# Two spare places in SBUF for expert weights, copied on by GpSimd, for experts 1 to 7

## The chip, the cores and the metric

One core of a Trainium2 chip runs the program. The metric is the device time of one execution in microseconds (us), of which less is better. Each kernel is timed as the median of several executions.

## What is computed

One decoder layer on 256 tokens of width 1024, all in float32. A mixing part (two kinds of attention, gates and an output projection) comes first. Then comes a mixture of 32 experts, of which each token takes four:

```python
logits = (xf @ w_router + b_router).astype(jnp.float32)
top_val, top_idx = lax.top_k(logits, TOP_K)           # TOP_K = 4 of 32
top_w = jax.nn.softmax(top_val, axis=-1)
...
hu = x_pad[toks] @ w_up[e] + b_up[e]                  # 1024 x 2048
return clamped_swiglu(hu) @ w_down[e] + b_down[e]     # 1024 x 1024
```

Every expert's weights are read once: 8 MB of w_up and 4 MB of w_down. The weights of 32 experts are 384 MB of the 465 MB that the program moves.

## The kernel before

**The ring.** All large weights pass through one ring in SBUF of `RING = 6` slots of 2 MB (128 partitions x 4096 float32). A list `front` holds the chunks of the mixing part in the order of their use; the experts follow it. An expert takes the six slots exactly once: four pairs of w_up (`up_load`, line 551, slots `NF` to `NF + 3`; a pair is the weights of two of the eight 128-row blocks kk) and two halves of w_down (`down_load`, line 555, slots `NF + 4` and `NF + 5`). A transfer into a slot waits until TensorE has read what lay in it.

**The order of the experts.** Expert 0 of the weights is always the first. The others are sorted on the chip by their number of tokens, and a constant table (`rank_at`, line 155: `ranks[1 + (3 * r + 5) % (E - 1)] = r + 2`) gives the place of each rank. Its first entry puts the largest of them (rank 2, r = 0) at place 6, the next at 9, 12 and so on. The order is written to `order_i` at line 1693 and announced by the semaphore `order_ready`. "Expert e" below is the e-th of this order.

**Classes.** An expert's count of tokens gives one of seven classes (`PASSES`). In class 0, with up to 32 tokens, four column blocks of the weights run side by side in the TensorE array; a larger class takes more matmuls for the same weights. The class decides how long TensorE needs for an expert, while the transfer is always 12 MB. From class 4 on, part of the sums in PSUM is set aside in `kept`, which lies in `xn`.

**SyncE (SP)** issues the weight transfers in a loop over the experts (line 564 on). Each issue waits for what frees its slot. For w_up pairs 0 to 2 that is `up_used`, which TensorE raises by one for each of the first six blocks kk of an expert. For pair 3 it is `up_full`, raised to 8 per expert when the up matmuls are done. For the two halves of w_down they are `dn_used` (3 per expert) and `dn_full` (4 per expert). SP takes its issues in order: a wait holds back all that stand behind it.

**TensorE** works through one expert after the other (line 935 on): the gate and token selection matrices (L947, in large classes L891), the bias (L964), the up matmuls (L972), which wait for `up_pair[j]` of each pair, the gathering of the next expert's tokens (L900), the transposes (L1009), the down matmuls (L1049), which wait for `dn_half[j]`, and the sum into PSUM by tokens (L1067). DVE and ScalarE apply the clamped SwiGLU between the two products and take results out of PSUM. GpSimd (POOL) has no part in the kernel.

**Memory.** Besides the ring there are `x_res`, `hT`, `ybT`, `silu_rep` and `area`, whose parts `xn` and `arena` are used for one thing after another. `region(at, shape)` is a view of the arena.

Of the kernel before, what the change touches and what calls it, by code (L numbers as in the profile page):

```python
# [21 lines left out]
ds = bass.ds  # L22

P = 128
D = 1024
KT = D // P
T = 256
TT = T // P
# [11 lines left out]
E = 32  # L40
TOPK = 4
F = 1024
FT = F // P
# [4 lines left out]
CW = 512  # L48
DQ = D // 4
RING = 6  # L50

# [21 lines left out]
MAX_U, MAX_T, MAX_D = 8, 4, 4  # L75
TRI = 384
# [118 lines left out]
def layer_kernel(nc, a, out):  # L195
    ctx = ExitStack()
    with ctx:
        def sb(name, width, dt=F32, rows=P):
            return ctx.enter_context(nc.sbuf_tensor(name, [rows, width], dt))

        def sem(name):
            return ctx.enter_context(nc.semaphore(name))
# [2 lines left out]
        ring = sb("ring", RING * KT * CW)  # L205
        cst = sb("cst", C_W)
        x_res = sb("x_res", TT * D)
        hT = sb("hT", KT * T)
        area = sb("area", TT * D + 14848)
        yaT = sb("yaT", 2 * T)  # L210
        ybT = sb("ybT", 4 * T)
        grow = sb("grow", D)
        late = sb("late", LATE_W)
        silu_rep = sb("silu_rep", KT * 32)
        mod = sb("mod", 48)
        small = sb("small", 96)
        rope = sb("rope", 6 * TT * HALF)
# [2 lines left out]
        order_i = sb("order_i", 2 * (E + 1), I32)  # L220

        xn = area[:, 0:TT * D]
        arena = area[:, TT * D:]

        cols = cst[:, C_COLS:C_COLS + R_N]
        bup, b_down_sb = late[:, 0:CW], late[:, CW:CW + DQ]
# [7 lines left out]
        def slot(g):  # L234
            s = g % RING
            return ring[:, s * KT * CW:(s + 1) * KT * CW]
# [9 lines left out]
        def region(at, shape):  # L246
            n = int(np.prod(shape))
            v = arena[:, at:at + n]
            if len(shape) == 2:
                v = v.rearrange("p (x y) -> p x y", x=shape[0])  # L250
            elif len(shape) == 3:
                v = v.rearrange("p (x y z) -> p x y z", x=shape[0], y=shape[1])
            return v
# [3 lines left out]
        vtok = region(3072, (TT, DIL_W + SB_W))  # L257
        qkT = region(5632, (12, T))
        sbT = region(8704, (8, T))
        gates = region(10752, (16, T))  # L260
        sbw = region(10752, (10, TRI))
        prob = xn[:, 0:NG * P + NG * T]

        def sb_weight(h):
# [12 lines left out]
        def dil_weight(i, g):  # L277
# [9 lines left out]
        hid = region(4096, (2, F))  # L287
        hidT = region(6144, (2, F))
        Y = hid
        S = region(10240, (TT, T))  # L290
        Sg = region(10752, (2, TT * P))
        GT = region(11264, (2, T))
        xw = region(11776, (8, T))
        pick = yaT[:, :].rearrange("p (c m) -> p c m", c=4)
        lg = region(13824, (8, TT * E))
        posm = region(14336, (TT, E + 1))
        gate = region(14336 + 2 * (E + 1), (TT, E + 1))
        top = region(14336 + 4 * (E + 1), (TT, 8))
        posm2 = region(14336 + 4 * (E + 1) + 16, (TT, E + 1))
        posm64 = region(0, (TT, E + 1))  # L300
        gT = region(14592, (T,))
        gate4 = region(11776, (TT, P))
        lpT = region(10240, (T,))

        ada_sums = [grow[:, 0:CW], grow[:, CW:D]] + [region(i * CW, (CW,)) for i in (0, 1, 2, 3, 8, 9)]
        row2 = region(4096, (D,))
# [36 lines left out]
        up_full, dn_full, dn_read, ht_full, ht_read, gt_full, gt_read, xg_full, xg_read = map(sem, (  # L343
            "up_full", "dn_full", "dn_read", "ht_full", "ht_read", "gt_full", "gt_read",
            "xg_full", "xg_read"))
        ada_sum, sum_zero, ld_bias = map(sem, ("ada_sum", "sum_zero", "ld_bias"))
        ld_gain = [sem("ld_gain1"), sem("ld_gain2")]
        up_pair = [sem(f"up_pair{i}") for i in range(KT // 2)]
        dn_half = [sem(f"dn_half{i}") for i in range(2)]
        up_used, dn_used = sem("up_used"), sem("dn_used")  # L350
        xe_full, xe_read = sem("xe_full"), sem("xe_read")
        spilled, restored = sem("spilled"), sem("restored")
        chain = sem("chain")
# [41 lines left out]
        NF = len(front)  # L395


        un = Units(bank_full, bank_free)
# [48 lines left out]
        for name, unit in [(f"adaq{q}", f"ar{q}") for q in range(QUARTERS)] + [("sbq", "sbq1"), ("sbk", "sbk1"),  # L447
# [3 lines left out]
            b, n = un.place[unit]  # L451
# [12 lines left out]
        def expert_at(eng, e):  # L464

            return eng.value_load(order_i[0:1, ds(e, 1)], min_val=0, max_val=E - 1)
# [57 lines left out]
        block = ctx.enter_context(nc.Block())  # L524


        @block.sync
        def _(sp):

            sp.dma_start(cst[:, 0:C_FIRST], a["cst"][:, 0:C_FIRST]).then_inc(ld_cst, 16)  # L530
            sp.dma_start(x3[:, 1, :], a["x"][0][P:T, :]).then_inc(ld_x[1], 16)

            def sbq_load(q):
                g = where["sbq"]
                done = sbq_part[q] if q < QUARTERS - 1 else slot_full[g % RING]
                ks = slice(2 * q, 2 * q + 2)
                sp.dma_start(chunk(g)[:, ks, :], front[g][0][:, ks, :]).then_inc(done, 16)

            for g, (src, kt, width) in enumerate(front):
                if names[g] == "sbq":  # L540
                    continue
                if g >= RING:
                    sp.wait_ge(*released[names[g - RING]])
                sp.dma_start(chunk(g, width, kt), src).then_inc(slot_full[g % RING], 16)
                for q in range(QUARTERS):
                    if names[g] == f"adaq{q}":
                        sbq_load(q)

            def up_load(e, j):
                src = a["w_up"][ds(e, 1), j, :, :]  # L550
                sp.dma_start(slot(NF + j), src.rearrange("e p n -> p (e n)")).then_inc(up_pair[j], 16)

            def down_load(e, j):
                src = a["w_down"][ds(e, 1), j, :, :]
                sp.dma_start(slot(NF + 4 + j), src.rearrange("e p n -> p (e n)")).then_inc(dn_half[j], 16)

            for j in range(KT // 2):
                sp.wait_ge(*released[names[NF + j - RING]])
                up_load(0, j)
            for j in range(2):  # L560
                sp.wait_ge(*released[names[NF + 4 + j - RING]])
                down_load(0, j)
            sp.wait_ge(order_ready, 1)
            with sp.Fori(1, E) as e:
                number = expert_at(sp, e)
                for j in range(KT // 2):
                    if j < KT // 2 - 1:
                        sp.wait_ge(up_used, (KT - 2) * e - (KT - 2) + 2 * j + 2)
                    else:
                        sp.wait_ge(up_full, MAX_U * e)  # L570
                    up_load(number, j)
                for j in range(2):
                    if j == 0:
                        sp.wait_ge(dn_used, (FT // 2 - 1) * e - (FT // 2 - 1) + 2)
                    else:
                        sp.wait_ge(dn_full, MAX_D * e)
                    down_load(number, j)
            for tt in range(TT):
                sp.wait_ge(out_ready, 2 * (tt + 1))
                sp.dma_start(out[0, tt * P:(tt + 1) * P, :], xn3[:, tt, :]).then_inc(stored, 16)  # L580
            sp.wait_ge(stored, 16 * TT)


        @block.tensor
# [712 lines left out]
        def _(v):  # L1297
            n_chain = [0]

            def link(ins):  # L1300

                n_chain[0] += 1
                ins.then_inc(chain, 1)
                v.wait_ge(chain, n_chain[0])
# [13 lines left out]
            for tt in range(TT):  # L1318
                ins = v.tensor_scalar(xn3[:, tt, :], x3[:, tt, :], small[:, 18 + tt:19 + tt], None, ALU.mult)
# [11 lines left out]
            n = TT * HALF  # L1331
            link(v.tensor_copy(small[:, 20:22], pos_i[:, :]))
            ang, turns, arg = rope[:, 0:n], rope[:, n:2 * n], rope[:, 2 * n:4 * n]
            for tt in range(TT):
                ins = v.tensor_scalar(ang[:, tt * HALF:(tt + 1) * HALF], cst[:, C_FREQ:C_FREQ + HALF],
                                      small[:, 20 + tt:21 + tt], None, ALU.mult)
# [3 lines left out]
            for q, (quarter, add) in enumerate(((0.0, 0.0), (0.25, float(np.pi / 2)))):  # L1340
                to = arg[:, q * n:(q + 1) * n]
# [22 lines left out]
            for q in range(QUARTERS):  # L1364
# [4 lines left out]
                ins = v.tensor_tensor(of, ps[un.bank(unit)][:, 0:4].rearrange("p (a k) -> p a k", a=2), bias, ALU.add)  # L1369
# [5 lines left out]
                for i in range(2):  # L1375
                    k = lo + i
                    ins = v.tensor_scalar(hT3[:, k, :], ps[un.bank(f"hT{q}")][:, i * T:(i + 1) * T],
                                          small[:, 64 + k:65 + k], mod[:, k:k + 1], ALU.mult, ALU.add)
# [89 lines left out]
            for i in range(SLOTS):  # L1468
                if i > 0:
                    for g in range(NG):  # L1470
                        un.wait_read(v, f"pT{i - 1}{g}")
                c = C_MASK
                un.wait_full(v, f"s{i}0")
                ins = v.tensor_tensor_reduce(out=prob[:, 0:TRI], in0=ps[2][:, 0:TRI], in1=cst[:, c:c + TRI],
                                             scale=1.0, scalar=-3e38, op0=ALU.add, op1=ALU.max,
                                             accum_out=small[:, 24:25])
                ins.then_inc(bank_free[2], 1)
                un.wait_full(v, f"s{i}1")
                ins = v.tensor_tensor_reduce(out=prob[:, TRI:TRI + 2 * T], in0=ps[3][:, :],
                                             in1=cst[:, c + TRI:c + TRI + 2 * T], scale=1.0, scalar=-3e38,  # L1480
                                             op0=ALU.add, op1=ALU.max, accum_out=small[:, 30:31])
# [29 lines left out]
            for m in range(KT):  # L1511
# [3 lines left out]
                ins = v.tensor_tensor(brw[:, 2 * (m % 2) + 1, :], b[:, T:2 * T], gates[:, KT + m, :], ALU.mult)  # L1515
                ins.then_inc(bank_free[un.bank(f"br{m}")], 1)
                un.wait_read(v, f"br{m}")
                ins = v.tensor_tensor(merged[:, m, :], brw[:, 2 * (m % 2), :], brw[:, 2 * (m % 2) + 1, :], ALU.add)
# [24 lines left out]
                                ALU.mult).then_inc(lmod_ready, 1)  # L1543

            logit_scale()
            link(v.memset(arena[:, 14336:14336 + 4 * (E + 1)], 0.0))
            link(v.memset(posm2, 0.0))
            link(v.memset(posm64, 0.0))
            v.wait_ge(ld_bias, 32)
# [311 lines left out]
```

## Time and profile before

| what | before |
|---|---|
| median of 3 executions | 1293.12 us (1292.77 to 1293.68) |
| the profiled execution | 1292.38 us |
| its span in the profile | 1290.2 us |
| TensorE busy | 1123.2 us, 87% |
| DVE, ScalarE, GpSimd busy | 24%, 24%, 0% |
| moved by transfers | 464.89 MB, mean 360 GB/s |
| chain that ended last | TensorE 58%, transfers 37% |

The profiled execution is one run of the same program with the hardware profiler. The page cuts its span into 40 slices of 32.3 us. The chain is followed back from the last instruction, at each step to what released it. PE is TensorE, DVE is VectorE, ACT is ScalarE, SP is SyncE; SPq is SP issuing transfers. "DMA share" is the mean busy share of the 16 DMA engines. `L972` is line 972 of the kernel. A name such as `ring<-in_w_up` gives what is written and what is read.

### The profile page before, as it was taken

To read this page: it belongs to the slowest core of one execution; us is meant where nothing else is said; L and a number is where in the kernel's file an instruction comes from. 1 tells how busy PE (TensorE), PEld (TensorE's weight loads), DVE (VectorE), ACT (ScalarE), POOL (GpSimd) and SP (SyncE) were. 2 spreads that over 40 slices of the span, in tenths; PEclk is the share of its full clock that TensorE was granted. 3 is DMA by queue.
4 is the path that set the end of the run, shared out by engine and by line. 5 is a ranking of instruction groups with operands and counts; after the bars stand their busy time and mean duration, and the time that the engine had idled before them with its cause. 6 is when DMAs were issued, how large, how long until landed. Compare 5 with 4: busy or idle time off the path is not lost.

```text
span 1290.2 us, 20882 instructions
## 1 busy us (share of the span) xinstructions
PE 1123.2 (87%) x7942; PEld 569.1 (44%) x7943; DVE 316.0 (24%) x802; ACT 314.2 (24%) x589; POOL 0.2 (0%) x4
## 2 busy tenths in 40 slices
PE   6999999998998669988988989979978688687785
PEld 4745788753444233443343443433433334233332
DVE  3045463462221110312121211212111112111112
ACT  2145422032222221112122221222222122222213
POOL 0000000000000000000000000000000000000000
PEclk9999999998999889989999999999999899899898
DMA  9932664553899999469999999999999999999995
GB/s 381 428 130 98 275 279 186 216 217 151 315 419 428 428 428 370 177 240 429 426 429 428 429 428 428 429 428 430 427 430 429 429 427 428 430 427 429 429 429 249
DMA packets 33740, 464.89 MB, mean 360 GB/s; under 512 B 4002, under 2 KB 4130, under 8 KB 5540
## 3 DMA queue, kind: packets, MB, share of 16 engines
q1 hardware_dynamic: 32688, 460.98, 85.4%
q10 hardware_dynamic: 1012, 3.34, 0.7%
q8 instruction: 30, 0.49, 0.2%
q14 instruction: 10, 0.08, 0.0%
HBM read 463.25 MB, written 1.05 MB: 360 GB/s over the span
## 4 chain that ended last, share of the span: by engine, by line
PE 58%; DMA 37%; DVE 3%; issue 1%; SPq 0%; ACT 0%; DVEq 0%; ACTq 0%
DMA ring<-in_w_up 33%; PE psum L972 20%; PE psum L595 17%; PE psum L1049 8%; DMA ring<-in_w_down 3%; PE psum L900 3%; PE psum L964 2%; PE psum L1067 2%; DMA ring<-in_ada_quarters 1%; PE psum L661 1%; DVE area L1754 1%; PE psum L601 1%; PE psum L947 1%; DVE area L1725 0%; PE psum L891 0%
## 5 line engine op out<-in xcount | busy, mean ns | idle before, releaser
L972 PE MATMUL psum<-ring,area 128*32 128x512 f32 (+2 forms) x2432 | 391.3, 632 | 77.9 <-DMA ring<-in_w_up 77.9
L972 PEld LDWEIGHTS psum<-ring,area 128*32 128x32 f32 (+2 forms) x2432 | 107.3, 122 | 352.0 <-issue 228.7
L1049 PE MATMUL psum<-ring,area 128*32 128x256 f32 (+2 forms) x2080 | 191.3, 419 | 23.6 <-DVE area L1739 14.8
L900 PEld LDWEIGHTS psum<-area,x_res 128*128 128x128 f32 x1056 | 124.5, 196 | 33.8 <-issue 33.8
L900 PE MATMUL psum<-area,x_res 128*128 128x128 f32 x1056 | 131.2, 283 | 1.7 <-DVE area L1634 1.7
L1049 PEld LDWEIGHTS psum<-ring,area 128*32 128x32 f32 (+2 forms) x2080 | 75.9, 115 | 128.4 <-issue 66.3
L1260 ACT ACTIVATE area<-area 128x256 f32<-128x256 f32 x51 | 21.3, 417 | 420.5 <-DVE area L1714 420.5
L1714 DVE TENSOR_SCALAR area<-psum 128x256 f32<-128x256 f32 x51 | 21.7, 425 | 405.6 <-PE psum L972 405.6
L1219 ACT ACTIVATE area<-psum,mod,small 128x128 f32<-128x128 f32 (+1 forms) x272 | 101.7, 455 | 58.2 <-PE psum L900 55.1
L1248 ACT ACT_TABLE_LOAD x32 | 41.1, 1283 | 281.9 <-PE psum L947 281.9
L595 PE MATMUL psum<-ring,hT 128*128 128x512 f32 (+1 forms) x192 | 77.5, 559 | 0.0
L595 PE MATMUL psum<-hT,ring 128*128 128x256 f32 x320 | 71.1, 381 | 0.0
L1067 PE MATMUL psum<-area 32*128 32x256 f32 (+2 forms) x608 | 54.2, 397 | 18.8 <-DVE area L1754 18.8
L1754 DVE COPY area<-psum 128x256 f32<-128x256 f32 (+1 forms) x39 | 19.2, 506 | 202.7 <-PE psum L1049 202.7
L595 PEld LDWEIGHTS psum<-hT,ring 128*128 128x128 f32 x320 | 60.1, 190 | 9.3 <-issue 1.3
L964 PE MATMUL psum<-late,yaT 128*32 128x512 f32 (+2 forms) x304 | 55.9, 638 | 0.0
L1067 PEld LDWEIGHTS psum<-area 32*128 32x128 f32 (+2 forms) x608 | 37.1, 185 | 40.5 <-DVE area L1754 36.2
L595 PEld LDWEIGHTS psum<-ring,hT 128*128 128x128 f32 x192 | 35.8, 190 | 35.9 <-issue 35.0
L1101 ACT ACTIVATE area<-psum 128x512 f32<-128x512 f32 (+2 forms) x44 | 22.8, 566 | 100.2 <-PE psum L595 90.3
L1634 DVE TENSOR_SCALAR area<-cst,area,small 128x256 f32<-128x256 f32 x66 | 24.3, 411 | 83.7 <-issue 83.7
L1260 ACT ACT_TABLE_LOAD x32 | 41.1, 1283 | 0.6
L1395 DVE SCALAR_TENSOR_TENSOR area<-ring,small,area 128x512 f32<-128x512 f32 x44 | 33.1, 752 | 4.0 <-issue 2.5
(201 smaller groups left out, 632.9 us busy)
## 6 DMA issues: line engine op xcount, KB each, us to landing
ring<-in_w_up SPq DMA_DIRECT2D x128, 2048.0 KB, 22.2
ring<-in_w_down SPq DMA_DIRECT2D x64, 2048.0 KB, 22.5
ring<-in_w_in SPq DMA_DIRECT2D x10, 2048.0 KB, 16.0
ring<-in_ada_w SPq DMA_DIRECT2D x8, 2048.0 KB, 13.1
ring<-in_ada_quarters SPq DMA_DIRECT2D x4, 2048.0 KB, 18.0
ring<-in_w_out SPq DMA_DIRECT2D x2, 2048.0 KB, 10.0
ring<-in_w_in SPq DMA_DIRECT2D x4, 512.0 KB, 18.7
ring<-in_w_branch_b SPq DMA_DIRECT2D x1, 2048.0 KB, 9.3
```

The lines of the kernel that those rows point to most:

```text
L595: ins = pe.matmul(s[0], s[1], s[2], start=s[3], stop=s[4], skip_group_check=True)
L900: ins = pe.matmul(ps[banks[i]][:, kk % 4 * P:(kk % 4 + 1) * P], x3[:, tt, kk * P:(kk + 1) * P], S[:, tt, 0:P], start=(tt == 0 and kk % 4 = ...
L964: pe.matmul(ps[b][g * P // G:(g + 1) * P // G, 0:w], pick[:, c0 // CW, 0:P // G], bup[:, c0 % CW:c0 % CW + w], start=True, stop=False, ski ...
L972: ins = pe.matmul(ps[b][g * P // G:(g + 1) * P // G, 0:w], XT[:, kk, t0:t0 + P // G], wt[:, c0:c0 + w], start=False, stop=kk == KT - 1, sk ...
L1049: ins = pe.matmul(ps[b][g * M:(g + 1) * M, 0:w], hidT[:, p, q * P + of * M:q * P + (of + 1) * M], down_weights(kk)[:, g * W + d * CW:g * W ...
L1067: ins = pe.matmul(acc4[:, g * 4 // G + q, tt, :], GT[r, p, tt * P:(tt + 1) * P], Y[r, p, q * DQ:(q + 1) * DQ], start=False, stop=True, ski ...
L1219: return act.activation(XT[:, k, to], of, ACT.Identity, scale=small[:, 72 + k:73 + k], bias=mod[:, 24 + k:25 + k])
L1248: act.activation(GT[:, 0:len(passes), :], ps[7][:, 0:len(passes) * T].rearrange("p (c t) -> p c t", t=T), ACT.Copy).then_inc(gt_read, 1)
L1260: act.activation(xw[:, 4 + u % 2, 0:w // 2], xw[:, u % 2, 0:w // 2], ACT.Sigmoid, scale=ALPHA).then_inc(sg_ready, 1)
L1395: link(v.scalar_tensor_tensor(out=to, in0=w[:, k, :], scalar=small[:, k:k + 1], in1=to, op0=ALU.mult, op1=ALU.add))
L1634: ins = v.tensor_scalar(S[:, tt, :], iota, posm[:, tt, ds(e, 1)], small[:, 42 + tt:43 + tt], ALU.is_equal, ALU.mult)
L1754: v.tensor_copy(Y[:, p, d * w:(d + 1) * w], ps[b][:, 0:w]).then_inc(dn_read, 1)
```

## The change

Two spare places of 2 MB (`extra`) are cut out of `area`. To make room, `hT`, `ybT` and `silu_rep` move into `area`, several regions get another address, and `posm64` moves into `rope`. For experts 1 to 7, w_up pairs 0 and 1 and the two halves of w_down land in the two spare places, first the pairs and then the halves, and GpSimd copies each into its ring slot in eight pieces of 128x512. A spare place takes its next load when GpSimd has copied the one before. Pairs 2 and 3 of these experts, and everything from expert 8 on, still land in the ring.

```diff
+BY_WAY = 8
...
-        hT = sb("hT", KT * T)
-        area = sb("area", TT * D + 14848)
+        area = sb("area", TT * D + KT * T + 14848 + 2048)
...
-        ybT = sb("ybT", 4 * T)
...
-        silu_rep = sb("silu_rep", KT * 32)
...
-        arena = area[:, TT * D:]
+        hT = area[:, TT * D:TT * D + KT * T]
+        arena = area[:, TT * D + KT * T:]
+        ybT, silu_rep = arena[:, 10752:10752 + 4 * T], arena[:, 11776:11776 + KT * 32]
+
+
+        extra = [area[:, TT * D:TT * D + KT * CW], arena[:, 8192:8192 + KT * CW]]
...
-        posm64 = region(0, (TT, E + 1))
...
+        posm64 = rope[:, 0:TT * (E + 1)].rearrange("p (x y) -> p x y", x=TT)
...
+        extra_full, extra_read = ([sem(f"{n}{j}") for j in range(2)] for n in ("extra_full", "extra_read"))
...
             sp.wait_ge(order_ready, 1)
-            with sp.Fori(1, E) as e:
+            un.wait_full(sp, "logit1")
+            with sp.Fori(1, BY_WAY) as e:
+                number = expert_at(sp, e)
+                for j in range(2):
+                    sp.wait_ge(extra_read[j], 2 * e - 1)
+                    sp.dma_start(extra[j], a["w_up"][ds(number, 1), j, :, :].rearrange("e p n -> p (e n)")
+                                 ).then_inc(extra_full[j], 16)
+                sp.wait_ge(up_used, (KT - 2) * e)
+                up_load(number, 2)
+                sp.wait_ge(up_full, MAX_U * e)
+                up_load(number, 3)
+                for j in range(2):
+                    sp.wait_ge(extra_read[j], 2 * e)
+                    sp.dma_start(extra[j], a["w_down"][ds(number, 1), j, :, :].rearrange("e p n -> p (e n)")
+                                 ).then_inc(extra_full[j], 16)
+            with sp.Fori(BY_WAY, E) as e:
...
+        @block.gpsimd
+        def _(gp):
+            def moved(j, to, landed):
+
+                for c in range(KT):
+                    ins = gp.tensor_copy(to[:, c * CW:(c + 1) * CW], extra[j][:, c * CW:(c + 1) * CW])
+                ins.then_inc(landed, 16)
+
+            for j in range(2):
+                gp.sem_inc(extra_read[j], 1)
+            for e in range(1, BY_WAY):
+                for j in range(2):
+                    gp.wait_ge(extra_full[j], 16 * (2 * e - 1))
+                    gp.wait_ge(up_used, (KT - 2) * (e - 1) + 2 * j + 2)
+                    moved(j, slot(NF + j), up_pair[j])
+                    gp.wait_ge(up_pair[j], 16 * e + 16)
+                    gp.sem_inc(extra_read[j], 1)
+                for j in range(2):
+                    gp.wait_ge(extra_full[j], 16 * 2 * e)
+                    if j == 0:
+                        gp.wait_ge(dn_used, (FT // 2 - 1) * (e - 1) + 2)
+                    else:
+                        gp.wait_ge(dn_full, MAX_D * e)
+                    moved(j, slot(NF + 4 + j), dn_half[j])
+                    gp.wait_ge(dn_half[j], 16 * e + 16)
+                    gp.sem_inc(extra_read[j], 1)
```

## Rows read from the trace of the kernel before

**Rows 1.** The page: busy time of the engines, and GB/s in 40 slices

```profile
PE 1123.2 (87%) x7942; PEld 569.1 (44%) x7943; DVE 316.0 (24%) x802; ACT 314.2 (24%) x589; POOL 0.2 (0%) x4
...
GB/s 381 428 130 98 275 279 186 216 217 151 315 419 428 428 428 370 177 240 429 426 429 428 429 428 428 429 428 430 427 430 429 429 427 428 430 427 429 429 429 249
```

**Rows 2.** The page: the chain that ended last, by line

```profile
DMA ring<-in_w_up 33%; PE psum L972 20%; PE psum L595 17%; PE psum L1049 8%; DMA ring<-in_w_down 3%; PE psum L900 3%; PE psum L964 2%; PE psum L1067 2%; DMA ring<-in_ada_quarters 1%; PE psum L661 1%; DVE area L1754 1%; PE psum L601 1%; PE psum L947 1%; DVE area L1725 0%; PE psum L891 0%
```

**Rows 3.** The chain in order of time, 385 to 601 us: start, length, what

```profile
384.95 21.22 DMA ring<-in_w_up
...
408.33 27.20 DMA ring<-in_w_up
...
437.70 27.20 DMA ring<-in_w_up
...
464.95 3.41 PE psum L972 x16
...
472.86 3.85 PE psum L1049 x64
...
478.36 1.10 issue
...
491.43 35.72 PE psum L972 x128
...
557.59 3.59 issue
...
563.73 8.55 PE psum L972 x64
...
580.64 20.50 DMA ring<-in_w_down
```

**Rows 4.** Busy time by stretch; last three columns TensorE clock, DMA share, GB/s

```profile
300.00:310.00 10.00, 7.57 (x28) 2.17 (x28) 1.62 (x5) 3.16 (x3) 0.00 (x0) 0.66 0.01 3
310.00:315.00 5.00, 5.00 (x32) 1.48 (x32) 0.00 (x0) 0.00 (x0) 0.00 (x0) 1.00 0.02 3
...
550.00:570.00 20.00, 15.86 (x102) 6.58 (x104) 3.39 (x8) 2.95 (x3) 0.00 (x0) 0.83 0.38 126
```

**Rows 5.** Timeline of SP's issues, in groups or singly: start, length, what

```profile
314.14 16.51 SPq L551 DMA_DIRECT2D ring<-in_w_up  x4
...
330.31 0.33 SPq L551 DMA_DIRECT2D ring<-in_w_up  x1
...
340.88 0.33 SPq L555 DMA_DIRECT2D ring<-in_w_down  x1
...
346.62 0.33 SPq L555 DMA_DIRECT2D ring<-in_w_down  x1
...
353.33 5.48 SPq L551 DMA_DIRECT2D ring<-in_w_up  x4
...
452.80 16.09 SPq L551 DMA_DIRECT2D ring<-in_w_up  x4
...
500.72 26.91 SPq L551 DMA_DIRECT2D ring<-in_w_up  x4
...
567.34 5.48 SPq L551 DMA_DIRECT2D ring<-in_w_up  x4
```

**Rows 6.** Timeline of DVE where the order is written

```profile
299.29 0.17 DVE L1693 CAST order_i<-psum 1x31 int32<-1x31 f32 x1
```

**Rows 7.** Groups by shape, 128x512 float32: busy us, mean ns, idle before

```profile
L1395 DVE SCALAR_TENSOR_TENSOR area<-ring,small,area 128x512 f32<-128x512 f32 x44 | 33.1, 752 | 4.0 <-issue 2.5
L1760 DVE COPY yaT<-cst 128x512 f32 x32 | 13.7, 427 | 46.9 <-issue 46.9
...
L1739 DVE COPY area<-psum 128x512 f32<-128x512 f32 x12 | 8.2, 690 | 9.5 <-PE psum L1009 9.3
...
L1190 ACT ACTIVATE area<-x_res 128x512 f32<-128x512 f32 x4 | 2.5, 630 | 2.5 <-DVE x_res L1601 2.4
```

**Rows 8.** The w_up transfers (line 551): time from issue to landing

```profile
DMA to landing us min/median/max: 7.5/22.2/27.2
```

More of the change, by code:

```diff
@@ L259, in layer_kernel @@
         sbT = region(8704, (8, T))
-        gates = region(10752, (16, T))
-        sbw = region(10752, (10, TRI))
+        gates = region(12288, (16, T))
+        sbw = region(12288, (10, TRI))
         prob = xn[:, 0:NG * P + NG * T]
@@ L289, in layer_kernel @@
         Y = hid
[L290 to L293, printed above, removed]
+        S = region(16384, (TT, T))
+        Sg = region(12288, (2, TT * P))
+        GT = region(12800, (2, T))
+        xw = region(13312, (8, T))
         pick = yaT[:, :].rearrange("p (c m) -> p c m", c=4)
[L295 to L299, printed above, removed]
-        posm64 = region(0, (TT, E + 1))
-        gT = region(14592, (T,))
-        gate4 = region(11776, (TT, P))
-        lpT = region(10240, (T,))
+        lg = region(15360, (8, TT * E))
+        posm = region(15872, (TT, E + 1))
+        gate = region(15872 + 2 * (E + 1), (TT, E + 1))
+        top = region(15872 + 4 * (E + 1), (TT, 8))
+        posm2 = region(15872 + 4 * (E + 1) + 16, (TT, E + 1))
+        posm64 = rope[:, 0:TT * (E + 1)].rearrange("p (x y) -> p x y", x=TT)
+        gT = region(16128, (T,))
+        gate4 = region(13312, (TT, P))
         ada_sums = [grow[:, 0:CW], grow[:, CW:D]] + [region(i * CW, (CW,)) for i in (0, 1, 2, 3, 8, 9)]
@@ L1545, in _ @@
             logit_scale()
-            link(v.memset(arena[:, 14336:14336 + 4 * (E + 1)], 0.0))
+            link(v.memset(arena[:, 15872:15872 + 4 * (E + 1)], 0.0))
             link(v.memset(posm2, 0.0))
```

## The prediction

> **What bounds the kernel now.** I read the page's slices first: the transfers are near 428 GB/s from the 18th slice to the end, with a hole of 177 and 240 just before, and GpSimd (POOL) is idle [rows 1]. The chain by line names the w_up transfers first [rows 2]. So the second half is bound by transfers, and a change helps only if it lets transfers run where they now stand still, or shortens what holds them up.
>
> The chain in order of time shows where that is. The w_up rows end (start plus length) at 406.17, 435.53 and 464.90, 29.4 us apart: six transfers of 2 MB, **4.9 us each** [rows 3]. In this stretch every microsecond of a transfer is one of the result. Then the chain is TensorE's own: the long expert from 478.36, 35.72 us of up matmuls at 491.43, and on to 561.18 (557.59 plus 3.59). It waits for no transfer there, and the engines stand idle 62% of 550 to 570 [rows 4]. From 580.64 on the chain is transfers again.
>
> Which expert is the long one follows from line 155: the largest but expert 0 goes to place 6. The issue groups agree: four w_up issues begin at 314.14 for expert 1, at 353.33 for 2, three more such groups are those of 3 to 5, then 452.80 for 6, 500.72 for 7 and 567.34 for 8 [rows 5]. There is a second hole, before: the order is written at 299.3 [rows 6], expert 1's first pair starts only at 314.14, and DMA is at 1 to 2% from 300 to 315 [rows 4].
>
> **What the change can give.** Expert 1's first two pairs can leave at once, so pairs 2 and 3 (still issued when TensorE has read their slots, the last at 330.31) no longer stand behind them, and w_down goes right behind pair 3 instead of at 340.88 and 346.62 [rows 5]. It can't use the long expert's hole. The new loop ends with expert 7, all of whose weights are in the ring before they are needed in both kernels (TensorE does not wait for them [rows 3]). Expert 8's first pair goes straight to the ring, and still waits until expert 7 has read pair 0, which is 567.34 today. So all that matters is **when the long expert starts**; behind it the two kernels run alike.
>
> **What it costs.** POOL copies four times 2 MB for each of 7 experts: 28 x 8 = 224 copies of 128x512. Let T be the time of eight with their waits. No such row exists: POOL has four small instructions, 0.2 us in all [rows 1]. The nearest rows at 128x512 are DVE's copy inside SBUF at 427 ns, ACT from SBUF at 630, DVE's plain copy at 690 and DVE's two-input operation at 752 [rows 7]. The 427 ns row is DVE at a doubled pace, as its copies from PSUM take 690. I take 690, the same operation at the single pace, plus 0.1 us of waits: **T = 5.6 us**. The ends are 427 ns (T = 3.4), and 0.95 us (T = 7.6), an estimate: a quarter over the slowest row, for an engine never seen at this. I exclude a free copy, since a copy moves every column.
>
> Three things follow from T, and I put them in sequence. A lone transfer lands 7.5 us after its issue [rows 8], 2.6 more than its 4.9 behind others: a restart costs 2.6.
>
> 1. Head start. Pair 3 of expert 1 is issued at 330.3 and lands at 337.8, w_down at 342.7 and 347.6. Their slots are free at 340.9 and 346.6, so the copies end at 342.7 + T = 348.3 and 353.9. Each releases a spare place: expert 2's pair 0 leaves at 348.5, pair 1 at 354.1, landing at 361.6. Before, pair 0 was issued at 353.33, landed at 360.8, and pair 1 at 365.7. Gain **4.1**. (The same arithmetic carried on to expert 3's pair 3 gives 404.9 against 406.17 measured, so it is good to about 1.)
>
> 2. The round. Both a pair and a w_down half use the same spare place, so the next pair 0 can't be issued before w_down's first half has landed and been copied, nor pair 1 before the second. SP issues in order: pairs 2 and 3, whose slots are long free, wait behind pair 1. Counted from the landing of w_down's first half, pair 1 leaves at 2T + 0.3, lands 7.5 later, and pairs 2, 3 and the next first half follow at 4.9 each: 2T + 22.5 = 33.7 against 29.4. Loss 4.3 a round; the rounds that count are 2 to 3, 3 to 4 and 4 to 5: **12.9**.
>
> 3. The last copy. Expert 5's second w_down half was in the ring at 464.90 + 2 x 4.9 = 474.7. Now its first half lands 4.9 before it and the second is copied 2T after that: 2T - 4.9 = **6.3** late. TensorE has only 0.1 of slack: its w_down matmuls run from 472.86 for 3.85 us with no wait, so it came to that half at about 474.8 [rows 3].
>
> Sum: -4.1 + 12.9 + 6.3 - 0.1 = **+15.0** (for T above 4.9 it is 10T - 41). Below 4.9 the second copy waits for its landing instead, a round is 27.4 + T, and the same three terms give -(10.3 - T) + 3(T - 2.0) + T = 5T - 16.3. It is zero at T = 3.3, 0.41 us for one 128x512.
>
> The rest I cost at nothing. Moved addresses change no instruction. SP's wait for the logits has long been met when the order is there. SP's issues stay six an expert. Extra waits on POOL have nothing else queued behind them. The copies' 224 x 0.69 = 155 us run on an idle engine. DVE is a different matter: the chain passes through it between w_up and w_down, and a copy of POOL in its way could hold it up. I take that at nothing, because a round is spent waiting for transfers: pair 1's copy ends about when pair 3 lands, and the DVE steps come after that.
>
> The rows put a doubled DVE copy at 427 ns and single ones near 690 [rows 7]. The Trainium skill, GPSIMD Engine Reference, section "Engine selection", says that a one-input operation runs at roughly line rate on GpSimd; by that and its 1.2 GHz a copy of 512 is some 0.43 us (estimate), and the sum is about +1. The same page, "Elementwise — side-by-side cycle accounting", has 769 ns for 512 elements in a tight loop, by which the sum would be about +21. No row here decides.
>
> **The rivals.** *A fast copy* (0.43 us or a little over, T = 3.4 to 3.6): 5T - 16.3 = +1, no change that can be measured. For it: 427 ns is reached by DVE. Against: only DVE at its doubled pace does so. 12%.
>
> *The restart is hidden*, faster: where the copy takes 0.57 (T = 4.6), a new issue comes just as the last transfer ends, and its start may overlap the other's tail. Then the round costs nothing (T + 0.3 is 4.9), the head start grows by 2.6 to 12.9 - T, and the sum is 2T - 12.9 = -3.7. It decides only for T up to about 5. Against: a lone transfer took 7.5 us at the least [rows 8]. 8%.
>
> *The long expert's hole is used after all*: two transfers, -9.8. The loop's bound speaks against it: no load of expert 8 goes to a spare place. 2%.
>
> *A slow or blocked copy* (0.95 us and over, by its own pace or because DVE and POOL hold each other up): 10T - 41 is +35 at 7.6 and +70 at 1.38 us a copy, twice DVE's. Against: DVE is busy only 24% [rows 1], and no row at this size is that slow. 10%.
>
> The Trainium skill, SBUF — State Buffer, section "Who interferes with whom", states that a DVE operation with two SBUF inputs and a GpSimd operation that reads SBUF contend; with POOL idle no row here shows it.
>
> **How the numbers follow.** The forecast has 68%, for T from 3.8 to 7.6. The profiled execution took 1292.38 (span 1290.2), 0.7 below the median of 1293.12, so 1293.1 + 15.0 = 1308. Within 0.2% (2.6 us, about what a measurement of this kernel tells from none): T to 3.8, 12%. Faster: 8 + 2 = 10%. Slower: 78%. The range runs from 1294 (fast copy) to 1331 (+35 at T = 7.6, and 3 for waits between DVE and POOL, an allowance): it leaves out the faster cases and the slowest.
>
> **What would show it.** POOL's mean for a 128x512 copy (0.69 by me) decides nearly all. Then: SP's issue of expert 2's pair 0 near 348 against 353.33; TensorE's waits in experts 3 to 5 ending at POOL, about 34 us apart instead of 29.4, and DMA at nine tenths there; the long expert 15 us later; expert 8's first issue later by the same, and 429 GB/s from there, as before. I am wrong if the period stays 29.4 with copies over 0.5 us (the restart is hidden), if the period is longer than 2T + 22.5 (something else holds POOL or SP), or if the time behind the long expert differs.

## The result, and the profile after

The changed kernel takes 1302.08 us (median of 4, 1299.70 to 1305.81) against 1293.4, a ratio of 1.007 with a 95% interval of [1.0045, 1.0094]: **slower, by 8.7 us** (0.7%) where 15.0 was forecast. The profiled execution is the slowest of the four: 1305.81 us, span 1303.7, 13.5 over the span before. The busy times, with GpSimd's, and GB/s in the 40 slices, in answer to [rows 1]:

```profile
PE 1131.3 (87%) x7942; PEld 576.1 (44%) x7943; DVE 319.4 (24%) x802; ACT 313.9 (24%) x589; POOL 128.6 (10%) x228
...
GB/s 378 426 125 97 289 259 210 197 221 181 332 369 378 373 367 380 259 170 430 426 428 430 428 427 429 429 428 428 430 428 428 428 430 428 427 430 428 428 428 257
```

Slices 12 to 15 had 419 to 428 GB/s and now have 367 to 378: in experts 2 to 5 the transfers no longer run without a gap. From slice 19 on both have 426 to 430 but for the last. SP's issues, in answer to [rows 5] (L574 pairs 0 and 1, L582 the w_down halves to the spare places, L556 the ring):

```profile
302.72 0.87 SPq L574 DMA_DIRECT2D area<-in_w_up  x2
...
333.12 0.85 SPq L582 DMA_DIRECT2D area<-in_w_down  x2
350.96 5.38 SPq L574 DMA_DIRECT2D area<-in_w_up  x2
...
385.09 5.79 SPq L574 DMA_DIRECT2D area<-in_w_up  x2
...
418.27 5.22 SPq L574 DMA_DIRECT2D area<-in_w_up  x2
...
451.92 5.21 SPq L574 DMA_DIRECT2D area<-in_w_up  x2
...
486.11 5.23 SPq L574 DMA_DIRECT2D area<-in_w_up  x2
...
581.30 5.46 SPq L556 DMA_DIRECT2D ring<-in_w_up  x4
```

Expert 1's w_down goes right behind pair 3 and expert 2's pair 0 leaves at 350.96 instead of 353.33. Since expert 0 started 2.3 us later in this execution, that is 4.6 us earlier by the kernel's own time. Then pair 0 goes out every (486.11 - 385.09) / 3 = **33.7 us**. Six transfers need 29.4. What fills the round stands in the chain in order of time, where [rows 3] had one long wait for w_up an expert:

```profile
423.16 9.29 DMA area<-in_w_up
...
432.50 4.52 POOL ring L609 x8
...
437.21 14.82 DMA area<-in_w_down
...
452.08 4.52 POOL ring L609 x8
...
456.80 9.18 DMA area<-in_w_up
...
466.04 4.65 POOL ring L609 x8
...
470.89 15.33 DMA area<-in_w_down
...
486.27 4.52 POOL ring L609 x8
...
576.99 0.95 issue
```

Land, copy, issue, land, copy: the chain runs around one spare place. Pair 0, issued at 418.27, was copied from 426.04 on, so it took 7.7 us to land. Pair 1, issued 4.9 us behind it and so for 2.8 us beside it, needed 9.3 (423.16 to 432.45), and its eight copies 4.5. GpSimd's timeline (start, length, what, idle before) shows the copies back to back and what they wait for:

```profile
413.55 4.51 POOL L609 COPY ring<-area 128x512 f32<-128x512 f32 x8 [9.96 <-DMA area<-in_w_down]
418.43 4.50 POOL L609 COPY ring<-area 128x512 f32<-128x512 f32 x8 [0.38 <-DMA area<-in_w_down]
426.04 4.70 POOL L609 COPY ring<-area 128x512 f32<-128x512 f32 x8 [3.10 <-DMA area<-in_w_up]
432.50 4.50 POOL L609 COPY ring<-area 128x512 f32<-128x512 f32 x8 [1.76 <-DMA area<-in_w_up]
```

One piece is 4.50 / 8 = 0.56 us from start to start, and a move with its wait about 4.9. TensorE's timeline shows the other end, w_down taken up when GpSimd has moved it:

```profile
486.03 1.94 PE L1097 MATMUL psum<-ring,area 128*32 128x256 f32 x32 [3.66 <-POOL ring L609]
490.83 3.57 PE L1097 MATMUL psum<-ring,area 128*32 128x256 f32 x32 [2.87 <-POOL ring L609]
...
497.23 0.78 PE L995 MATMUL psum<-cst,area 128*128 128x128 f32 x4 [1.12 <-issue]
```

The two waits for GpSimd, 3.66 and 2.87 us, are those for the copies of the two halves; before, TensorE had no such wait. The last row is the long expert's start: 497.23 against 479.46 (478.36 plus 1.10 in [rows 3]).

### The profile page after: what moved, and what is told of

Same layout as the page of the kernel before. It is cut to its first block, busy times and chain, and to the rows that moved or that the text cites. A ratio compares the mean times of both kernels' runs of the same rounds, so it can differ in the third digit from the quotient of the medians.

```text
span 1303.7 us, 21159 instructions
## 1 busy us (share of the span) xinstructions
PE 1131.3 (87%) x7942; PEld 576.1 (44%) x7943; DVE 319.4 (24%) x802; ACT 313.9 (24%) x589; POOL 128.6 (10%) x228
## 4 chain that ended last, share of the span: by engine, by line
PE 53%; DMA 40%; POOL 3%; DVE 2%; issue 1%; SPq 0%; ACT 0%; DVEq 0%; ACTq 0%; POOLq 0%
DMA ring<-in_w_up 25%; PE psum L643 17%; PE psum L1020 17%; PE psum L1097 7%; DMA area<-in_w_down 6%; DMA ring<-in_w_down 5%; POOL ring L609 3%; PE psum L948 3%; DMA area<-in_w_up 3%; PE psum L1012 2%; PE psum L1115 2%; DMA ring<-in_ada_quarters 1%; PE psum L709 1%; PE psum L649 1%; DVE area L1802 1%
## 5 line engine op out<-in xcount | busy, mean ns | idle before, releaser
L1097 PE MATMUL psum<-ring,area 128*32 128x256 f32 (+2 forms) x2080 | 196.9, 432 | 36.6 <-POOL ring L609 17.5
L609 POOL COPY ring<-area 128x512 f32<-128x512 f32 x224 | 128.4, 623 | 447.7 <-PE psum L1020 316.9
L643 PE MATMUL psum<-ring,area 128*128 128x512 f32 (+2 forms) x320 | 114.8, 597 | 0.3 <-DMA ring<-in_ada_quarters 0.2
L643 PE MATMUL psum<-area,ring 128*128 128x256 f32 x384 | 87.5, 385 | 0.0
L643 PEld LDWEIGHTS psum<-area,ring 128*128 128x128 f32 x384 | 73.4, 193 | 11.3 <-issue 1.3
L643 PEld LDWEIGHTS psum<-ring,area 128*128 128x128 f32 (+1 forms) x320 | 49.8, 176 | 54.7 <-issue 53.1
```

The source lines that it names most:

```text
L609: ins = gp.tensor_copy(to[:, c * CW:(c + 1) * CW], extra[j][:, c * CW:(c + 1) * CW])
L643: ins = pe.matmul(s[0], s[1], s[2], start=s[3], stop=s[4], skip_group_check=True)
L1097: ins = pe.matmul(ps[b][g * M:(g + 1) * M, 0:w], hidT[:, p, q * P + of * M:q * P + (of + 1) * M], down_weights(kk)[:, g * W + d * CW:g * W ...
```

## The experiments

The table divides each profiled execution by three rows of TensorE's timeline: the first gate matmuls of expert 0, of the long expert (6) and of expert 8. All in us. The ratio is that of the timed runs, not of the one profiled. What stands ahead of expert 0 (302.4 to 306.3 us) is the rest of the span.

```
kernel                     ratio [95%]              0 to 6   6 to 8   8 to end  span
before                     1                        177.0    103.1    707.6    1290.2
before, again              (one run)                177.7    103.3    707.7    1293.1
the change                 1.0070 [1.0045, 1.0094]  192.5     99.4    707.1    1303.7
the change, again          1.0091 [1.0059, 1.0122]  189.1     96.8    707.2    1298.9
expert 1 only              1.0001 [0.9985, 1.0018]  177.1    103.3    707.2    1292.4
experts 1 and 2            0.9956 [0.9939, 0.9972]  173.0    102.1    707.0    1285.5
experts 1 to 8             1.0052 [1.0034, 1.0070]  192.0     96.7    704.8    1299.6
one piece copied of 8      0.9942 [0.9925, 0.9958]  174.4     94.4    707.4    1280.7
eleven pieces instead of 8 1.0182 [1.0161, 1.0204]  205.2     95.7    707.2    1312.6
pair 3 last                1.0019 [1.0006, 1.0032]  183.8     97.8    707.2    1293.2
up only, to 7              0.9947 [0.9931, 0.9964]  172.1     97.1    707.4    1282.4
up only, to 8              0.9935 [0.9921, 0.9949]  173.3    101.8    702.2    1281.2
up only, to 8, again       0.9954 [0.9941, 0.9967]  173.1    101.8    701.6    1280.4
up only, to 30             0.9944 [0.9928, 0.9960]  173.2    101.8    702.2    1283.6
```

**The change again.** No edit.

> The changed kernel unaltered, as the measure for the others. Median +8 to +10 us against the kernel before; its executions spread over several us. Round theory (a spare place is held by landing, copy and restart, and SP's order holds pairs 2 and 3 behind it): SP's issues of pair 0 for experts 3 to 7 are 33 to 34.5 us apart where the transfers alone need 29.4.

Median 1302.65 against 1293.7. Pair 0 of experts 3 to 6 leaves at 384.20, 417.36, 450.42 and 483.77, 33.2 us apart. Counted from expert 0's start, the long expert starts 12.1 us later than before here, 15.5 in the first trace. One execution, of 1315.45 us, lies about 10 us above the others and was not traced.

**Is it the copy's length?** One piece is copied, the other seven eighths are left out, with all waits kept:

```diff
-                for c in range(KT):
+                for c in range(1):
```

> GpSimd copies one piece of 128x512 of each 2 MB instead of eight, so that seven eighths of what lands in the spare places is left out of the computation; all waits stay. T falls from 4.85 to about 0.9 us. Round theory: a round of 29.4 again, the head start grows to 6, in all 5 us faster than before. If instead the waits and the reuse of a place cost without the copy (restart alone), a round stays above 31 and the kernel is not faster than before.

Faster than before by 7.5 us in the medians, with all transfers through the spare places. SP's timeline:

```profile
379.63 5.21 SPq L574 DMA_DIRECT2D area<-in_w_up  x2
...
410.10 5.22 SPq L574 DMA_DIRECT2D area<-in_w_up  x2
...
439.66 5.23 SPq L574 DMA_DIRECT2D area<-in_w_up  x2
...
469.48 5.30 SPq L574 DMA_DIRECT2D area<-in_w_up  x2
```

30.5, 29.6 and 29.8 apart: the round is that of the transfers again. But of the gain only 2.6 us lie ahead of the long expert, where 6 were expected; in the trace the stretch from it to expert 8 is shorter by 8.7 (94.4 against 103.1), of which more below.

**A longer copy.** Three more pieces go from the spare place into columns of `xn` that are not in use:

```diff
+                for c in range(3):
+                    gp.tensor_copy(xn[:, (c + 1) * CW:(c + 2) * CW], extra[j][:, c * CW:(c + 1) * CW])
```

> Each move copies three pieces more, from the spare place into columns of xn that no expert here uses: T from 4.85 to about 6.5 us. Round theory: above 4.9 a round grows by twice T, the sum by ten times: +24 to +30 against before, a period of 36.5 to 37. If the copies only cost by disturbing other engines, the loss grows with their number, 11/8 of 9 = +12.

22.8 us slower than before in the medians, and in SP's timeline:

```profile
389.80 6.93 SPq L574 DMA_DIRECT2D area<-in_w_up  x2
...
425.55 6.74 SPq L574 DMA_DIRECT2D area<-in_w_up  x2
...
461.33 6.73 SPq L574 DMA_DIRECT2D area<-in_w_up  x2
...
496.96 6.74 SPq L574 DMA_DIRECT2D area<-in_w_up  x2
```

35.7 us apart. With T = 11 x 0.56 + 0.4 = 6.6 the prediction's 2T + 22.5 is 35.7. Both the period and the loss are a little under what was expected of this run. The loss grew by 14 us for three eighths more copying: a cost in proportion to the copies is out.

**Is it the copying, or the order of the places' use?** The same 28 moves, but pair 3 goes last in experts 2 to 7:

```diff
-            with sp.Fori(1, BY_WAY) as e:
+            with sp.Fori(1, 2) as e:
...
+            with sp.Fori(2, BY_WAY) as e:
...
+                up_load(number, 2)
+                for j in range(2):
+                    sp.wait_ge(extra_read[j], 2 * e)
...
+                sp.wait_ge(up_full, MAX_U * e)
+                up_load(number, 3)
```

> For experts 2 to 7 SP issues pair 3 after the two w_down halves, so that between two uses of a spare place always three transfers lie; the same 28 moves and copies. Round theory: a period of 29.4 to 30 in experts 3 to 5, but TensorE ends each expert later behind pair 3; the long expert starts 3 to 5 us later than before instead of 15, result +3 to +5. If the copies themselves cost: no better than the changed kernel.

A round of 29.5 (L588 is pairs 0 and 1 here), with every copy made:

```profile
379.71 5.38 SPq L588 DMA_DIRECT2D area<-in_w_up  x2
...
409.38 5.25 SPq L588 DMA_DIRECT2D area<-in_w_up  x2
...
438.64 5.37 SPq L588 DMA_DIRECT2D area<-in_w_up  x2
...
468.18 5.22 SPq L588 DMA_DIRECT2D area<-in_w_up  x2
```

From one landing in a place to the next three transfers now pass, 14.7 us where w_down to pair 0 had 9.8, and they cover copy, issue and landing. The busy time by stretch says it in one row (fifth column GpSimd; last columns: clock, DMA share, GB/s); first the changed kernel, then this one:

```profile
385.00:475.00 90.00, 65.20 (x524) 29.44 (x524) 16.96 (x39) 19.53 (x37) 50.85 (x88) 0.89 0.93 379
```

```profile
385.00:475.00 90.00, 63.88 (x546) 29.98 (x546) 17.41 (x39) 19.55 (x37) 55.38 (x96) 0.88 1.01 427
```

GpSimd is as busy, and the transfers run at 427 GB/s instead of 379. What is left, 6.8 us until the long expert, is TensorE finishing each expert behind pair 3: for expert 5 pair 3 landed at 473.05, and the rest of that expert ran to 487.06. I had expected 3 to 5. In the medians it is 1.9 us slower than before, where 3 to 5 were expected.

**How much is the head start, and does the layout cost?** `BY_WAY = 2`, then 3:

> Spare places for expert 1 only, so that the new layout, the second loop and four moves are there, but expert 2's pair 0 still waits for expert 1's in the ring. Round theory: no change, within 2.6 us of before; expert 2's pair 0 is issued as long after the start of expert 0 as before. If the layout or the loop costs by itself, it is slower by that much.

> Spare places for experts 1 and 2 only (28 - 20 = 8 moves instead of 28). Round theory: the head start at expert 2 is kept and no bound round follows, so 3.6 to 4.9 us faster than before. Rival (the new memory layout or the second loop costs by itself, a fixed sum): slower than before by some of the 9 us. Rival (POOL's copies slow DVE or TensorE in proportion): about a quarter of the loss, +2.

With expert 1 only nothing changes (1.0001): layout, second loop and four moves cost nothing that can be measured, and w_down sent early is of no use while expert 2's pair 0 waits for the ring (it leaves 51.0 us after expert 0's start, before 50.9). With experts 1 and 2 the head start stays (4.0 us until the long expert, 5 in the medians) and no round is bound.

**Can the long expert's hole be used?** `BY_WAY = 9`:

> Spare places for experts 1 to 8. Round theory: the long expert starts as late as in the changed kernel, but expert 8's pairs 0 and 1 are loaded in its shadow and pair 2 can leave when expert 7 has read its own: 6.4 us less than the changed kernel, so about +2 to +3 against before. If the hole behind the long expert can't be used for another reason: as the changed kernel, or slower by one more round of 4 us.

The expectation was missed: 7.3 us slower than before where 2 to 3 were expected. The medians don't tell it from the changed kernel (1.0052 and 1.0091, intervals that overlap). The stretch from expert 8 to the end took 704.8 instead of 707.2, so there is a gain, but of 2.4 and not 6.4. In expert 8 TensorE now waits 1.7 us for GpSimd's copy of that expert's own second w_down half.

**Using each place once a round.** All four pieces of expert 1 go through the places, and for experts 2 on the two w_up pairs alone, to expert 7, 8 or 30:

```diff
+            with sp.Fori(2, BY_WAY) as e:
...
+                    sp.wait_ge(extra_read[j], e + 1)
+                    sp.dma_start(extra[j], a["w_up"][ds(number, 1), j, :, :].rearrange("e p n -> p (e n)")
+                                 ).then_inc(extra_full[j], 16)
...
+                sp.wait_ge(dn_used, (FT // 2 - 1) * e - (FT // 2 - 1) + 2)
+                down_load(number, 0)
+                sp.wait_ge(dn_full, MAX_D * e)
+                down_load(number, 1)
```

> As the kernel in which w_up pairs 0 and 1 alone go through the spare places from expert 2 on, but ending with expert 7. Round theory: head start kept, nothing gained behind the long expert: 3.6 to 4.9 us faster than before. If w_down's copies were not what made the round long, it is as slow as the changed kernel.

> Spare places for all four pieces of expert 1, and for w_up pairs 0 and 1 alone of experts 2 to 8; w_down of 2 to 8 goes straight to the ring. A spare place is then used once in a round and has 29.4 us for landing, copy and restart. Round theory: no loss in experts 3 to 6, head start 3.6 to 4.9 kept and 6.4 gained behind the long expert: 10 to 11 us faster than before, 1283. Rival (the copying itself costs): 18 instead of 28 moves, so still slower than before.

To 7 it is 6.7 us faster than before (3.6 to 4.9 expected), to 8 it is 8.8 (10 to 11 expected). The head start is kept (173 us until the long expert), and with expert 8 included the rest takes 702.2 instead of 707.4: **5.2 us** of the long expert's hole, near the 6.4 expected. The two medians differ by less than their intervals, though. In the trace to 8 the stretch from the long expert to expert 8 took 4.7 us more than in that to 7, and the clock was lower in the two parts that grew: 1.7 us ahead of the up matmuls (0.83 against 1.00) and 3.0 in expert 7 (0.86 against 1.00).

> As the kernel that sends w_up pairs 0 and 1 of experts 2 to 8 through the spare places, but for experts 2 to 30. In the trace of that one a transfer lead of some 3 us at expert 9 (45 us of TensorE) shrinks to 1 us behind it, with 344 GB/s in 645 to 650 us, since the ring was full. Theory: two more places carry the lead past each large expert, no round is bound by them (29.4 us for one use), so 2 to 5 us less than the kernel to 8, near 1281. If POOL's copies cost anything by themselves, 62 instead of 18 moves show it: 3 us or more slower than the kernel to 8.

> The kernel to 8 again, beside the one to 30 on the same chip: 1284 to 1286, 0.65% below before as at the first time.

The kernel to 8 now has 1287.60 us, 5.7 below before, outside the 1284 to 1286 expected; so that it beats the kernel to 7 in total time is not shown. To 30 and to 8 are the same (0.9944 and 0.9954, both 702 from expert 8 on). My theory that more places would carry the lead further fell. But 62 moves cost no more than 18, which is the strongest row against a cost of copying by itself.

**The kernel before, again.**

> The kernel before, unaltered, for a second trace. If the 2 to 3 us by which expert 0 starts later in the traces with spare places are a matter of the granted clock near 200 to 250 us in single executions and not of the change, this trace too may show a start later than 302.4 or the same clock dip; from expert 0's start to the long expert's it takes 177.0 again, within 1.

177.7 us to the long expert, and a start of expert 0 at 304.40 with a clock of 0.95 in 230 to 250 us, where the first trace had 302.44 and 1.00. A later start of expert 0, by 1 to 4 us in the other traces, is thus seen without the change too.

## Why the prediction came out as it did

**The round** was the right mechanism: 33.7 us forecast, 33.7 and 33.2 measured, against 29.4. A shorter copy or another order of use brought it back to 29.5 to 30, a longer copy made it 35.7, and the number of moves by itself cost nothing that can be measured.

But that the number met is luck: two of its terms were off and cancelled. T was 5.6 by DVE's single-pace copy of 690 ns [rows 7]; a piece took 0.56 us, so T is 4.9. And a restart was 2.6, from the shortest landing of 7.5 [rows 8]. In the bound rounds pair 0 took 7.7 to 8.8 us to land and pair 1, issued 4.9 us behind it with pair 0 still under way, 8.3 to 9.3: I had put a lone transfer's landing where there was none. So the period of 33.7 was longer than 2T + 22.5 with the true T, 32.3, which the prediction had named as a sign of being wrong. With T = 4.9 and a landing of 7.5 the sum is 5T - 16.3 = 8.2; a landing of 8.8 adds 1.3 to each of the three rounds and takes 1.3 from the head start, 13.4. The traces show 12.1 and 15.5.

**The head start**, 4.1 by forecast, is 4.0 where it stands alone. **The last copy** shows in TensorE's two waits for GpSimd (3.66 and 2.87 us), its size only as part of the sum. Together the three terms gave +15.5 and +12.1 in the two traces, where +15.0 was forecast.

**The step that failed is "behind it the two kernels run alike".** From the long expert to expert 8 the changed kernel took 99.4 and 96.8 us, not 103.1, and gave back 3.7 and 6.3 of its loss. On the mean of the two traces 13.8 less 5.0 leaves 8.8: this is the difference between 15 and 9, and the prediction had named it, too, as a sign of being wrong. Two stretches differ. In the rows the clock column is the third from the right. First the stretch ahead of the long expert's up matmuls, of before, of after, and of the change again:

```profile
479.50:491.40 11.90, 11.90 (x53) 7.83 (x53) 1.25 (x4) 5.91 (x12) 0.00 (x0) 0.71 1.01 428
...
557.60:582.60 25.00, 19.91 (x189) 9.35 (x189) 3.87 (x11) 6.38 (x12) 0.00 (x0) 0.86 0.64 258
```

```profile
497.20:510.80 13.60, 13.57 (x53) 9.52 (x53) 1.25 (x4) 5.91 (x12) 5.91 (x11) 0.62 1.01 429
...
577.00:596.60 19.60, 17.09 (x188) 8.97 (x188) 3.91 (x11) 6.37 (x12) 0.00 (x0) 1.00 0.75 299
```

```profile
494.90:505.90 11.00, 10.98 (x52) 6.89 (x52) 1.65 (x4) 5.91 (x12) 5.90 (x11) 0.77 1.01 432
```

The same 53 matmuls (52 in the third row's window) last 11.9, 13.6 or 11.0 us at a mean clock of 0.71, 0.62 or 0.77, and only 8.6 in the trace of the kernel with w_up alone to 7, at 1.00. TensorE comes there from waiting for transfers, and how much of the stretch it then has at the full level differs from trace to trace, even of one kernel. Against before, this stretch took 1.6 us more in one trace of the changed kernel and 0.9 less in the other, so it is not what the change gives back. It may be part of why executions of one kernel spread, 6 us for the changed kernel and 8 for the one before (1288.15 to 1296.57 in 17), but only two of each were traced.

Second, expert 7, the second row of each: 25.0 us before, 19.6 after, and 19.5 when the change ran again. This is the steady part, 5.4 us, about half of it the wait at its start and half the clock. The wait marked "issue" ahead of it is 3.59 us before and 0.95 after, and the clock 0.86 against 1.00. In all six traces where expert 7's w_down went through the spare places that wait was 0.9 to 1.4, and the clock in expert 7 1.00; in the eight others the wait was 3.6 to 3.9, and the clock 0.86 to 0.93 in seven of them. What goes with it is the way of the second w_down half of expert 7. Before, it is issued when the long expert's down matmuls end, and after it lies in a spare place by then and GpSimd copies it:

```profile
552.45 0.33 SPq L555 DMA_DIRECT2D ring<-in_w_down  x1
```

```profile
547.22 0.85 SPq L582 DMA_DIRECT2D area<-in_w_down  x2
...
571.82 4.70 POOL L609 COPY ring<-area 128x512 f32<-128x512 f32 x8 [4.76 <-PE psum L1097]
```

So in the 4 us ahead of expert 7's start the DMA share is 0.44 to 1.03 in the eight traces, and 0.03 to 0.04 in five of the six (0.33 in that of experts 1 to 8). In all fourteen the start comes 3.5 to 4.0 us after one packet of the queue that the profile lists as "instruction". With w_down in a spare place that packet comes while TensorE still has about 2.5 us of matmuls left, else about when they end. That the transfer in flight is what holds it back fits this, but no run separates the two, and the cause stays open.

**The rivals.** The fast copy is out (0.56 us, not 0.43), and so is the hidden restart. The hole is not used by this change, as the loop's bound said. A piece took 0.56 us. The Trainium skill, GPSIMD Engine Reference, "Engine selection", puts one-input operations at roughly line rate, about 0.43 us (estimate), and its "Elementwise — side-by-side cycle accounting" has a loop example of 769 ns; the run lies between. Of the slow or blocked copy, the slow part is out. DVE does slow down beside GpSimd's copies, but it costs nothing that can be measured here. The kernel to expert 30, groups by shape (mean ns before the last bar):

```profile
L1703 DVE TENSOR_SCALAR area<-cst,area,small 128x256 f32<-128x256 f32 x66 | 34.1, 557 | 82.5 <-issue 82.4
```

Before, the same line (L1634) had:

```profile
L1634 DVE TENSOR_SCALAR area<-cst,area,small 128x256 f32<-128x256 f32 x66 | 24.3, 411 | 83.7 <-issue 83.7
```

It prepares the next expert, and TensorE waits for it only once, for 1.7 us, in both traces. The Trainium skill, SBUF — State Buffer, "Who interferes with whom", counts `tensor_scalar` among the operations that can enter a mode with both ports and then contend with GpSimd; the rise from 411 to 557 ns agrees.

## What to carry to other kernels

A buffer in a chain of landing, copy and restart has a round of its own. Count the transfers between two of its uses before giving it a second use: here only two transfers of 4.9 us, 9.8 in all, had their place between the landing of a w_down half and that of the next pair in the same spare place, where copying, issuing and landing took 4.9 + 8.7. A queue that issues in order passes such a wait on to everything behind it, also to loads whose place is free. And where TensorE waits for transfers, the clock with which it enters the next long piece of work is part of the time: read it by stretch before two traces are compared.

Of the kernels that compute everything, those that use a place once a round have the lowest times, 0.9935 to 0.9954 of the kernel before. The one with spare places for experts 1 and 2 alone, at 0.9956, has an interval that overlaps theirs.

## What was not expected of the hardware

A float32 copy of 128x512 inside SBUF takes GpSimd 0.56 us from start to start, less than DVE's 0.69 from PSUM and more than DVE's 0.43 inside SBUF. A transfer of 2 MB issued with little in flight took 7.5 to 9.3 us to land, against 4.9 in a full stream. TensorE's wait of 3.6 to 3.9 us on entering another class's code was 0.9 to 1.4 us, with the same TensorE code and data, in the kernels where the w_down half that is otherwise in flight at that moment already lay in a spare place.
